# Expert stages of a two-block transformer: scatter per expert, 16 KB pieces of w2, and a fourth place for w1

## What was changed

Four things change in the expert stages. The scatter runs for each expert, as four products of 32 rows each (one per tile of tokens and half of the columns), where it ran for each pair of experts with four products of 128 rows. The rows of w2 are taken so that a partition reads 16 KB in one piece, where it read two of 8 KB; the columns of w1 and w3 are taken in another order to match, by the access pattern of the product. The w1 of the fourth expert is loaded into x and h, once x is kept in the accumulators and h has been gathered, and its slot goes to the fifth expert's w1 and so on. VectorE gates an expert's result in one operation on 128 partitions, where it took two on 64.

```diff
@@ -78,6 +78,8 @@
 
     SLOTS = 3
     LOADS = tuple(len(range(slot, E, 3)) for slot in range(3))
+    SPARE = 3
+    LOADS_W1 = tuple(1 + len(range(4 + slot, E, 3)) for slot in range(3))
 
     def __init__(self, stage, mem, extra, w_grp, b_grp, w_rtr, b_rtr, w1, w3, w2):
         self.mem = mem
...
         self.w1, self.w3 = ups(w1), ups(w3)
-        self.w2 = w2.rearrange("(j two) (half p c) n -> two j p half c n", two=2, half=2, p=P)
+        self.w1_of, self.w3_of = (w.rearrange("e (p c) n -> e p c n", p=P) for w in (w1, w3))
+        self.w2_of = w2.rearrange("e (p k) n -> e p k n", p=P)
+        self.w2 = w2.rearrange("(j two) (p k) n -> two j p k n", two=2, p=P)
 
     def load_w1(self, sp, slot, u, pair):
 
@@ -99,13 +104,26 @@
 
     def load_w3(self, sp, slot, u, pair):
         sp.dma_start(self.slots[slot][1], self.w3[u, pair]).then_inc(self.w3_landed[slot], 16)
+
+    def load_spare(self, sp, half, place):
+        src = self.w1[self.SPARE % 2, self.SPARE // 2][:, half * 4:half * 4 + 4]
+        sp.dma_start(place.rearrange("p t n -> p (t n)").rearrange("p (c n) -> p c n", c=4), src).then_inc(self.spare_landed, 16)
+
+    def load_w1_of(self, sp, slot, e):
+        sp.dma_start(self.slots[slot][0], self.w1_of[e]).then_inc(self.w1_landed[slot], 16)
+
+    def load_w3_of(self, sp, slot, e):
+        sp.dma_start(self.slots[slot][1], self.w3_of[e]).then_inc(self.w3_landed[slot], 16)
+
+    def load_down_of(self, sp, slot, e):
+        sp.dma_start(self.slots[slot][2], self.w2_of[e]).then_inc(self.w2_landed[slot], 16)
 
     def load_up(self, sp, slot, u, pair):
         self.load_w1(sp, slot, u, pair)
         self.load_w3(sp, slot, u, pair)
 
     def load_down(self, sp, slot, u, pair):
-        sp.dma_start(self.slots[slot][2].rearrange("p (half c) n -> p half c n", half=2), self.w2[u, pair]).then_inc(self.w2_landed[slot], 16)
+        sp.dma_start(self.slots[slot][2], self.w2[u, pair]).then_inc(self.w2_landed[slot], 16)
 
     def load_router(self, sp):
 
...
     sel = [flat_hT[:, t * D:t * D + PICKS] for t in range(TILES)]
...
+    y = flat_hT[:, 0:D].rearrange("p (u n) -> p u n", u=2)
...
-    selT = selT.rearrange("p (t n) -> p t n", t=TILES)
+    selT = selT.rearrange("p (u n) -> p u n", u=2)
...
-    ST = bank_T[:, 256:512].rearrange("p (t n) -> p t n", t=2)
+    ST = bank_T[:, 256:512].rearrange("p (u n) -> p u n", u=2)
...
@@ -193,27 +211,40 @@
         experts.load_up(sp, 2, 0, 1)
         sp.wait_ge(x_kept, 4)
         experts.load_down(sp, 2, 0, 1)
+        sp.wait_ge(rows_ready, TILES)
+        sp.wait_ge(placed, 1)
+        experts.load_spare(sp, 0, x)
         sp.wait_ge(steps_ready, 1)
+        sp.wait_ge(gathered, len(GATHERS))
+        experts.load_spare(sp, 1, h)
         rounds = steps(sp)
         with sp.Fori(0, rounds) as r:
+            def refill_w1(k, off):
+
+                early = isinstance(k, int) and k == 0 and off <= experts.SPARE + 3
+                sp.wait_ge(w1_used, r * E + k * 6 + (off - 3 if early else off - 2))
+                experts.load_w1_of(sp, (off - 1) % 3, k * 6 + off)
+
+            def refill_w3(k, off):
+
+                sp.wait_ge(up_done, r * E + k * 6 + (off - 2))
+                experts.load_w3_of(sp, off % 3, k * 6 + off)
+
             def refill_down(k, off):
 
                 sp.wait_ge(down_done, r * E + k * 6 + (off - 2))
-                experts.load_down(sp, off % 3, off % 2, k * 3 + off // 2)
-
-            def refill_up(k, off):
-
-                slot, u, pair, done = off % 3, off % 2, k * 3 + off // 2, r * E + k * 6 + (off - 2)
-                sp.wait_ge(w1_used, done)
-                experts.load_w1(sp, slot, u, pair)
-                sp.wait_ge(up_done, done)
-                experts.load_w3(sp, slot, u, pair)
+                experts.load_down_of(sp, off % 3, k * 6 + off)
 
             def refill(k, off):
 
-                refill_up(k, off)
-                if not (isinstance(k, int) and k * 6 + off == 3):
+                early = isinstance(k, int) and k == 0
+                if early:
+                    refill_w1(k, off + 1)
+                refill_w3(k, off)
+                if not early or off > 3:
                     refill_down(k, off - 1)
+                if not early:
+                    refill_w1(k, off + 1)
 
             for off in range(3, 6):
                 refill(0, off)
@@ -221,13 +252,17 @@
                 for off in range(6):
                     refill(k, off)
             last = E // 6
-            refill(last, 0)
+            refill_w3(last, 0)
+            refill_down(last, -1)
             refill_down(last, 0)
-            refill_up(last, 1)
+            refill_w1(last, 1)
+            refill_w3(last, 1)
             refill_down(last, 1)
             with sp.If(rounds > r + 1):
 
                 sp.wait_ge(down_done, r * E + E)
+                experts.load_spare(sp, 0, x)
+                experts.load_spare(sp, 1, h)
                 for slot, u, pair in ((0, 0, 0), (1, 1, 0), (2, 0, 1)):
                     experts.load_up(sp, slot, u, pair)
                     experts.load_down(sp, slot, u, pair)
...
-
-            pe.wait_ge(landed[slot], nth * 16)
+        spare = [part.rearrange("p t n -> p (t n)")[:, c * FF:(c + 1) * FF] for part in (x, h) for c in range(4)]
+
+        def up(w, out, landed, used, u, nth):
+
+            pe.wait_ge(landed, nth * 16)
             for c in range(DC):
                 for half in range(2):
-                    m = nc.tensor.matmul(out[64 * half:64 * half + 64, :], xw[:, u, c, :],
-                                         w[:, c, half * HALF:(half + 1) * HALF],
+                    m = nc.tensor.matmul(out[64 * half:64 * half + 64, :].rearrange("p (q c) -> p q c", c=2), xw[:, u, c, :],
+                                         w[c].rearrange("p (q half c) -> p half q c", half=2, c=2)[:, half],
                                          start=(c == 0), stop=(c == DC - 1), skip_group_check=True)
             m.then_inc(used, 1)
 
-        def up_first(e, u, slot, nth, fresh=False):
-
+        def up_first(e, u, place, fresh=False):
+
+            slot, nth = place
             pe.wait_ge(xw_ready, e + 1)
             if not fresh:
                 pe.wait_ge(hm_ready, e - 1)
-            up(experts.slots[slot][0], H1[u], w1_landed, w1_used, u, slot, nth)
+            if slot is None:
+                up(spare, H1[u], experts.spare_landed, w1_used, u, nth)
+            else:
+                up([experts.slots[slot][0][:, c] for c in range(DC)], H1[u], w1_landed[slot], w1_used, u, nth)
 
         def up_second(u, slot, nth):
-            up(experts.slots[slot][1], H3[u], w3_landed, up_done, u, slot, nth)
+            up([experts.slots[slot][1][:, c] for c in range(DC)], H3[u], w3_landed[slot], up_done, u, nth)
 
         def turn(e):
 
...
         def turn_sel(q):
 
             pe.wait_ge(selw_built, q + 1)
-            for t in range(TILES):
-                m = nc.tensor.transpose(ST[:, t, :], selw[:, t, :], ident[:, :])
+            for u in range(2):
+                m = nc.tensor.transpose(ST[:, u, :], selw[:, u, :], ident[:, :])
             m.then_inc(sel_turned, 1)
 
-        def scatter(q):
+        def scatter(e, u, q):
 
             for c in y_copied:
-                pe.wait_ge(c, q * 2 + 2)
+                pe.wait_ge(c, e + 1)
             pe.wait_ge(selT_copied, q + 1)
-            for t in range(TILES):
-                for half in range(2):
-                    nc.tensor.matmul(bank_acc[2 * t + half][:, :], selT[:, t, :], y[:, half, :], start=False, stop=False,
+            for half in range(2):
+                for t in range(TILES):
+                    rows = slice(64 * half + SEATS * t, 64 * half + SEATS * (t + 1))
+                    nc.tensor.matmul(bank_acc[2 * t + half][:, :], selT[rows, u, :], y[rows, u, :], start=False, stop=False,
                                      skip_group_check=True).then_inc(scattered[2 * t + half], 1)
 
         pe.wait_ge(first_dve, 1)
...
@@ -358,43 +400,58 @@
 
                 return off % 3, r * experts.LOADS[off % 3] + k * 2 + (off // 3 + 1)
 
+            def first_of(k, off):
+
+                if isinstance(k, int) and k * 6 + off == experts.SPARE:
+                    return None, r * 2 + 2
+                slot = off if isinstance(k, int) and k * 6 + off < experts.SPARE else (off - 1) % 3
+                nth = 1 if isinstance(k, int) and k * 6 + off < experts.SPARE else k * 2 + ((off + 2) // 3)
+                return slot, r * experts.LOADS_W1[slot] + nth
+
             def step(k, off):
 
-                e = base + (k * 6 + off)
+                e, first = base + (k * 6 + off), isinstance(k, int) and k == 0
                 slot, nth = turn_of(k, off)
                 before = turn_of(k, off - 1) if off else turn_of(k - 1, 5)
-                u, second = off % 2, isinstance(k, int) and k * 6 + off == 1
-                up_first(e, u, slot, nth, second)
```

(88 more changed lines are left out.)

## The computation

```python
    top_w = jax.nn.softmax(top_logits, axis=-1) * grp_prob
    ...
    for e in range(N_EXPERTS):
        hid = jax.nn.silu(t @ w_gate[e]) * (t @ w_up[e])
        out = out + combine[:, e:e + 1] * (hid @ w_down[e]).astype(f32)
```

## Where the time went without the edit

| what | before |
|---|---|
| time, median of 3 (range) | 2041.05 us (2039.57 to 2042.87) |
| time of the profiled execution | 2040.27 us |
| its span | 2038.1 us |
| TensorE busy | 1897.1 us (93%) |
| VectorE busy | 544.3 us (27%) |
| ScalarE busy | 362.1 us (18%) |
| moved by DMA | 727.05 MB, mean 357 GB/s |
| granted TensorE clock, mean | 0.995 |

### One profiled run, no edit

One profiled execution on the slowest core, in us unless ns is written; L12 is line 12 of the kernel. 1 busy time (PEld: TensorE's weight loads), 2 busy tenths in 40 slices (PEclk: granted clock), 3 DMA queues, 4 the chain that ended last, 5 costly groups with the idle time before them and its releaser, 6 DMA issues. The chain is left out here.

```text
span 2038.1 us, 28418 instructions
## 1 busy us (share of the span) xinstructions
PE 1897.1 (93%) x11286; PEld 982.1 (48%) x11286; DVE 544.3 (27%) x1266; ACT 362.1 (18%) x804; POOL 3.1 (0%) x7
## 2 busy tenths in 40 slices
PE   6999999988888999999989888999999999989887
PEld 3444555444444345555544444455545555544443
DVE  1344322211222324422221112324544211111112
ACT  2332200000000232300000000224323111111111
POOL 0000000000000000000000000000000000000000
PEclk9999999999999999999999999999999999999999
DMA  9979999999999985799999999742238999999997
GB/s 359 301 260 348 385 422 425 425 427 425 425 426 405 301 293 200 320 425 422 427 424 426 425 426 424 268 149 100 83 124 354 379 424 423 427 424 426 425 427 292
DMA packets 128832, 727.05 MB, mean 357 GB/s; under 512 B 19327, under 2 KB 25834, under 8 KB 79610
## 3 DMA queue, kind: packets, MB, share of 16 engines
q1 hardware_dynamic: 127464, 725.26, 88.1%
q10 hardware_dynamic: 1298, 0.78, 0.2%
HBM read 724.17 MB, written 1.84 MB: 356 GB/s over the span
## 5 line engine op out<-in xcount | busy, mean ns | idle before, releaser
L297 PE MATMUL psum<-arena,norm_w 128*64 128x256 f32 x6144 | 700.1, 381 | 52.1 <-DMA arena<-in_moe_w_dram 31.8
L297 PEld LDWEIGHTS psum<-arena,norm_w 128*64 128x64 f32 x6144 | 434.1, 137 | 316.8 <-issue 54.9
L328 PE MATMUL psum<-arena,hT 128*64 128x512 f32 x1536 | 349.6, 597 | 35.0 <-DMA arena<-in_moe_w_dram 21.2
L409 DVE TENSOR_TENSOR hT<-psum,arena 64x512 f32<-64x512 f32 x128 | 88.2, 689 | 520.9 <-PE psum L328 520.0
L328 PEld LDWEIGHTS psum<-arena,hT 128*64 128x64 f32 x1536 | 107.3, 137 | 243.8 <-issue 220.9
L501 ACT ACTIVATE hT<-psum 128x256 f32<-128x256 f32 x96 | 36.9, 384 | 1002.8 <-PE psum L297 1002.8
L348 PE MATMUL psum<-hT 128*128 128x512 f32 x384 | 177.6, 605 | 7.7 <-DVE hT L409 6.0
L2389 PE MATMUL psum<-arena,hT 128*128 128x512 f32 (+1 forms) x352 | 152.5, 582 | 0.5 <-DVE hT L2749 0.5
L348 PEld LDWEIGHTS psum<-hT 128*128 128x128 f32 x384 | 69.0, 189 | 97.9 <-issue 85.0
L762 DVE COPY hT<-psum 128x256 f32<-128x256 f32 x96 | 40.8, 425 | 261.8 <-PE psum L316 261.8
L2389 PEld LDWEIGHTS psum<-arena,hT 128*128 128x128 f32 x352 | 64.3, 190 | 67.1 <-issue 63.9
(11 more groups left out here) (434 smaller groups left out, 1175.9 us busy)
## 6 DMA issues: line engine op xcount, KB each, us to landing
arena<-in_moe_w_dram SPq DMA_DIRECT2D x192, 2048.0 KB, 36.2
arena<-in_w_gate_dram SPq DMA_DIRECT2D x32, 2048.0 KB, 33.7
arena<-in_w_up_dram SPq DMA_DIRECT2D x32, 2048.0 KB, 35.1
arena<-in_w_down_dram SPq DMA_DIRECT2D x32, 2048.0 KB, 31.1
arena<-in_ada_w_dram SPq DMA_DIRECT2D x24, 2048.0 KB, 15.5
arena<-in_w_in_dram SPq DMA_DIRECT2D x10, 2048.0 KB, 8.6
arena<-in_odd_w_in_dram SPq DMA_DIRECT2D x6, 2048.0 KB, 10.4
arena<-in_even_w_in_dram SPq DMA_DIRECT2D x4, 2048.0 KB, 20.6
```

What stands on the lines that cost most here:

```text
L297: m = nc.tensor.matmul(out[64 * half:64 * half + 64, :], xw[:, u, c, :], w[:, c, half * HALF:(half + 1) * HALF], start=(c == 0), stop=(c = ...
L328: m = nc.tensor.matmul(bank_Y[64 * half:64 * half + 64, :], hTs[:, k % 2, (k // 2) * 64:(k // 2) * 64 + 64], experts.slots[slot][2][:, k, ...
L409: return nc.vector.tensor_tensor(y[BLOCK * u:BLOCK * (u + 1), half, :], bank_Y[rows, :], gate2[rows, half * 512:half * 512 + 512], ALU.mult)
```

## Expected

The prediction took weight transfers to bound the expert stages. Savings of 14.7 us in the stream and 2 to 4 us in the tail made about 17.5 us per stage, 52 us for three: 1989 us, between 1972 and 2020.

## Timing with the edit

Change in run time: -1.1%.

The changed kernel took 2020.21 us (median of 4, 2016.94 to 2021.84) against 2040.99 us before: a ratio of 0.9894, 95% interval 0.9882 to 0.9907, 20.8 us less. That is faster, as forecast, and clear of the uncertainty, but by 1.1% only: just outside the range of 1972 to 2020 us, and 40% of the 52 us expected.

The account below looks back on a forecast made before the run.

Parts of the forecast that it names:

- The transfers bound the stages: Expert stages: transfers take 14.8 us per expert against TensorE's 13.4; after the change 14.4 against 12.8 to 13.7.
- The spare w1 fills a hole: Nearly empty slices at 840 to 855 us: the spare w1 lands there, so one 4.9 us load leaves the stream.
- w2 in 16 KB pieces: Expert stream: a load takes 4.81 us on average; 82 x 0.12 us and the spare load give 14.7 us per stage.
- Four products of 32 rows overlap: Scatter on TensorE: 1.2 to 2.1 us per expert, if four row tiles overlap at least like two.
- The strongest way to slower: Scatter: 32-row tiles run one after the other, 3.7 us per expert, kernel about 2105 us; chance of slower 0.08.
- The shorter final scatter and the single gate operation: TensorE's tail of 31 us behind the last wait for w2: 2 to 4 us less.
- a milder miss: Weight loads: piece size does not matter, which leaves the kernel at some 2018 us; no chance of its own given.

## Review

### Why the prediction was right in direction and wrong in size

The main cause of the 20.8 us is that the expert stages are bound by their weight transfers, and the change takes transfer time out of them: from the first refill of a stage to the product with w2 of the thirtieth expert it was 414.1, 413.6 and 413.3 us, and is 407.3, 407.5 and 406.9, 19.3 us less in three stages. With the whole scatter put back as it was, the kernel still took 2022.12 us and had the same three stretches within 0.7 us, so the scatter is no cause of them.

**The transfers bound the stages: right.** The scatter by expert alone makes TensorE's work per pair 1.4 us shorter and left the three stretches at 413.8, 414.3 and 413.3 us.

**The spare w1 fills a hole and takes one load of 4.9 us out of each stage: right.** With the spare place alone the kernel took 2025.37 us, 0.9913 of the time before; one load per stage is 14.7 us, and 16.6 were measured between the medians. A single traced execution, the longest of four, shows 11.2 us of it in the three stretches.

**w2 in 16 KB pieces would lift the mean rate so that a load takes 4.81 us and not 4.93: wrong, and this is the term that was mis-sized.** It was to give 82 x 0.12 = 9.8 us per stage. The prediction took slices of 436 and 405 GB/s, each about as long as one load, for the rates of 16 KB and 8 KB pieces. The packets say otherwise: 8 KB take 315 ns and 16 KB take 616, that is 416 against 425 GB/s, 2% apart and not 8%. For 27 loads of w2 this is 27 x 0.1 = 2.7 us per stage. With w2 in 16 KB pieces alone the kernel took 2034.18 us, 7.8 us less, and the stretches lost 5.8 us in all, where 29 were forecast. With w1 and w3 cut into pieces of 8 KB, as w2 was, it took 2055.73 us and moved 420 GB/s, where the reading of the slices would have it at 408 and some 2095 us. What a traffic of all 16 KB pieces really reaches is 427 to 428 GB/s. This term explains 22 to 24 of the 31 us that were missed.

**Four products of 32 rows overlap, and TensorE stays under the transfers: right, and better than bounded.** They take 1.14 us per expert, where 1.2 to 2.1 were put down (by the prediction's rows for two tiles, 3.7 x 0.141 / 0.235, the upper bound would have been 2.2). The Trainium skill, "TensorE: Matmul & The Clock Gate", section "Measured speedup vs the span model", gives 3.07 times for four row tiles of 32; the traces here have 3.70 us for four full products and 1.14 for four row tiles, 3.2 times, and agree. The strongest way to slower, the tiles one after the other, did not occur.

**The shorter final scatter and the single gate operation save 2 to 4 us of each stage's tail: right for the second stage only.** The tail runs from the product with w2 of the thirtieth expert to the first transpose of what follows, or to the end. The three tails changed by -1.8, -4.0 and +4.5 us: 1.3 us saved, where some 8 were forecast (17.5 less 14.7 us per stage), so this step accounts for another 7 us of the miss. It failed in two ways. First, the shorter final scatter was counted in every stage. The time from its start to the end of the tail fell from 4.6 to 2.8 us in the second stage, but only from 5.4 to 5.1 in the first, where the transposes wait for VectorE's normalised h, and from 11.1 to 10.7 in the third; and the third stage has no gate operation to shorten. Second, the new order at a stage's end was put at nothing. In the third stage ScalarE copies half of each result, and its copy for the thirty-first expert stands behind its silu for the thirty-second. The new order on TensorE asks for that copy before it turns the thirty-second's product, so it waited 2.41 us; behind that the granted clock fell to its lower level, and the product with w2 took 6.43 us and not 3.65. With that one copy moved ahead the kernel took 2014.85 us, 5.4 us less than the change, and the product took 3.65 us again. The scatter by expert alone, 2036.75 us, shows the same tails in its traced execution: -1.0, -3.8 and +5.3 us.

The prediction named a milder miss, piece size without effect, at some 2018 us, and 2020.21 lies beside it. That is luck: the size did have an effect, and the tails gave less than that sum has for them.

What stays open: the two transfer savings give 24.4 us by the medians of separate kernels and 19.7 together, with the scatter of before, while in the traced stretches they give 17.0 apart and 19.0 together. The intervals allow both, and no run settles whether it is more than the spread between executions. The granted clock also fell behind the first two stages: the transposes behind the second took 3.39 us where they took 2.01. What this costs the kernel is not shown, as all that lies outside stretches and tails was 697.6 us with the change, 695.0 before, and 694.5 with the copy moved ahead, where those transposes were as slow (3.51 us). Nor was it tried whether the low clock goes away when the ends of these stages are filled.

### What to carry to other kernels

Where transfers bound a stage, look for idle transfer time ahead of it and for any memory that is dead by then: each load moved there was worth about its full duration here, 4.9 us per stage. Do not read the rate of a kind of transfer from slices that are about as long as one transfer; take it from packet durations or from long windows of kernels that hold only that kind. When an engine's order is changed at a stage's end, follow each new wait to the engine that serves it and to what stands ahead there: here an idle time of 2.4 us on TensorE cost another 2.8 in clock. And before a shorter last operation is counted as saved, look at what the next stage waits for: of 2.6 us, 0.3 arrived in the first stage.

### What the runs showed of the hardware

- Piece size still matters a little above 8 KB: 420 GB/s with all weights in pieces of 8 KB (each of those loads of w1 and w3 also issued as two), 425 with a third of the bytes so, 427 to 428 with all in 16 KB.
- A moving operand read in pairs of 32-bit columns (8 bytes of every 16) makes a product of 32 records take 3.84 us where it took 3.67. In the stream, where TensorE waits for the transfers, no cost of it shows; in the tail 64 records took 7.42 us against 7.08.
- The granted clock fell to its lower level at stage ends in some kernels and not in others. The transposes behind the second stage took 3.39, 3.64 and 3.51 us in the three kernels with the scatter by expert, and 2.00 to 2.04 us in the five without it. Behind the first stage it is not the scatter alone: the second group of transposes there took 1.82 to 1.94 us in those three, but also 1.95 with the scatter put back and 1.75 with w1 and w3 in 8 KB, against 1.13 in the other three. What decides it there stays open.
